# First dilated group by tiles of 128 queries and 256 keys, values in short steps

## The chip, the cores and the metric

The kernel runs on the 8 cores of one Trainium2 chip, in one launch. Each core computes one quarter of one of two sequences (cores 0 to 3 the first, 4 to 7 the second), with no exchange between cores. The metric is the device time of the slowest core.

## The reference

Two layers over 512 tokens of width 1024, for two inputs. The first layer (A) holds what is changed: attention of eight heads of width 128 in three dilated groups, each with its own q, k and v, joined by a softmax over the groups' sums, and gated; beside it a memory attention of four heads. The second layer (B) is a gated linear attention.

```python
DIL_GROUPS = ((128, 1), (512, 4), (2048, 16))
...
    valid = (jnp.abs(delta) <= C) & (key_pos >= 0) & (key_pos < S)
    s = jnp.where(valid[None, :, :, None], s + bias[None, None, None], NEG)
    m = jnp.max(s, axis=-1, keepdims=True)
    p = jnp.exp(s - m)
    l = jnp.sum(p, axis=-1, keepdims=True)
    o = jnp.einsum('bnrhij,bnjrhe->bnirhe', (p / l).astype(v.dtype), vn)
    lse = (m + jnp.log(l))[..., 0]
...
    wts = jax.nn.softmax(jnp.stack(lses, 0), axis=0)
    o = jnp.sum(wts[..., None] * jnp.stack(outs, 0).astype(F32), axis=0)
```

With C = 64, a query of the first group sees keys at most 64 tokens away; in the second at most 64 steps of 4 tokens, in the third keys 16 tokens apart. So 128 queries in a row need 256 keys of the first group.

## The kernel before

One list, STEPS, gives the order of work (program_steps). Every engine runs through it in order and does its share of each step; semaphores join them. A core computes all 512 tokens of layer A.

Every large product is made of three matmuls (three, L381 to L383): operands are split into a high and a low part of the fp32r format, and high x high, high x low and low x high are added. ScalarE writes each weight part's high half (w_hi, L935), VectorE its low half (w_lo, L1240). A unit (kinds gate, qm and qk) computes two column blocks of 128 by a scheme with seven products over half the rows and columns instead of eight: A11, SUM21, DIFF, CROSS, FALL, A12, A22. Each is one step of twelve matmuls over 256 columns. DIFF, FALL and A22 add onto the bank of A11, so TensorE must wait until the result before them has been read from it: by ScalarE (product, L956) for A11, SUM21, DIFF and A22, by VectorE (product, L1247, sum at L1256) for CROSS, FALL and A12. Four of the seven weight blocks are sums that GpSimd forms in w_raw (sum_weights, L640), a ring of 6144 columns that SyncE fills by DMA; a slot is filled when the parts that lay there have their low halves (RAW_AFTER). parts_by_step plans at which step each part is split (MAKE_AHEAD), up to 3072 columns ahead of its use; ScalarE and VectorE do this at the end of the step.

The tokens of layer A are ordered by residue modulo 4. For each head h there are four steps v (24 matmuls each over 384 columns: the values of the three groups for 128 tokens), then 3 x 7 products for q and k of the groups. Between them stand the attention steps of the head before:
- S (four): scores of one residue against all 512 keys of group 0 (banks 2), and 128 keys each of groups 1 and 2 in fp32 (bank 3). VectorE adds the bias and takes the minimum (L1457, L1459, L1462), ScalarE takes the exponential over 768 columns (L944), VectorE scales by the sum's reciprocal (L1319, L1321).
- T (four): six transposes of 128 x 128 (L776) into banks 4 and 5, which ScalarE copies to pT (L1089, L1090).
- PV: values times probabilities in fp32, four matmuls over 512 columns (L781) and eight over 128 (L785); each leaves two records. VectorE multiplies by the gate (L1478).

q and k of group 0 are split at the first v step of the next head (ScalarE L1037, VectorE L1416). After unit (h, 2) GpSimd halves the bias for the next head (L656), once the score minima of the head before are done. Head 7's attention stands among the products of gate units 2 and 3. After the attention follow the output product (wout), whose sum with x is L1490, and layer B.

## Time and profile before

| | |
|---|---|
| Median of 3 runs | 966.95 us (966.53 to 967.17) |
| Profiled execution, slowest core (3) | span 960.4 us |
| All cores of it | 938.9 to 960.4 us |
| PE / DVE / ACT / POOL busy | 885.9 / 592.4 / 470.2 / 254.5 us |
| Dilated stage (heads 0 to 7) | some 139 to 690 us |

The span is 6.6 us below the median. Engines: PE is TensorE (PEld its weight loads), DVE VectorE, ACT ScalarE, POOL GpSimd, SP SyncE. L12 is line 12 of the kernel. A row's releaser ("<-") is what ended the idle time before an instruction. Durations of matmuls overlap, so their cost is read from start to start. The granted clock of TensorE is a share of 2.4 GHz.

### The profile page before, as it was taken

Reading aid. Unit: us, or ns where it says so; the run is one execution under the profiler, and the core shown is the slowest. Engines: PE = TensorE matmul, PEld = TensorE weight load, DVE = VectorE, ACT = ScalarE, POOL = GpSimd, SP = SyncE. Lnnn points to the kernel's source line nnn. Section 1 sums busy time; section 2 is a strip of 40 time slices with the busy share of each in tenths; the row PEclk is TensorE's granted clock in tenths of the full one; section 3 lists DMA queues with packets and bytes.
Section 4 is the critical chain, followed back from the end, with each engine's and each line's share of the span. In section 5 each row is a group of like instructions: output and inputs, shape, how many; then the busy total and the mean of one; then the engine's idle time right before and its main releaser. Section 6 shows DMA issues by size and latency. Waiting matters only on the chain.

```text
span 960.4 us, 14175 instructions; the slowest of 8 cores (938.9 to 960.4 us)
## 1 busy us (share of the span) xinstructions
PE 885.9 (92%) x5394; PEld 793.7 (83%) x5394; DVE 592.4 (62%) x1029; ACT 470.2 (49%) x926; POOL 254.5 (26%) x151
## 2 busy tenths in 40 slices
PE   2779999999999999999999999999899989999985
PEld 0569988989899889898999989998688866888764
DVE  2977633654766566656665676667764555466965
ACT  3655434544535436344454454544743445436664
POOL 1534120410642534517325264263000100000000
PEclk9787888889999999999999999999999999999988
DMA  9122431121131131221322123121732541224562
GB/s 270 45 88 88 130 112 67 56 77 67 56 121 45 34 143 56 88 77 35 121 76 79 45 78 125 41 88 40 246 111 88 170 169 66 66 88 154 187 195 100
DMA packets 22123, 95.72 MB, mean 100 GB/s; under 512 B 2532, under 2 KB 2548, under 8 KB 21672
## 3 DMA queue, kind: packets, MB, share of 16 engines
q1 hardware_dynamic: 20304, 87.04, 26.8%
q0 software_dynamic: 1664, 7.49, 2.4%
q8 instruction: 44, 0.72, 0.3%
q10 hardware_dynamic: 88, 0.28, 0.1%
q14 instruction: 23, 0.19, 0.1%
HBM read 94.28 MB, written 0.52 MB: 99 GB/s over the span
## 4 chain that ended last, share of the span: by engine, by line
PE 69%; DVE 15%; ACT 6%; issue 5%; DMA 4%; POOL 1%; ACTq 0%; SPq 0%; DVEq 0%; POOLq 0%
PE bank L381 20%; PE bank L383 19%; PE bank L382 19%; DVE w_lo L1240 6%; PE bank L781 3%; DMA w_raw<-in_weights 3%; ACT w_hi L935 2%; PE bank L776 2%; PE bank L785 1%; POOL w_raw L640 1%; DMA b_wg<-in_wg 1%; PE bank L770 1%; PE bank L809 1%; PE bank L797 1%; DVE y L1300 1%
## 5 line engine op out<-in xcount | busy, mean ns | idle before, releaser
L1240 DVE TENSOR_TENSOR w_lo<-w_raw,w_hi 128x512 fp32r<-128x512 f32 (+1 forms) x396 | 342.6, 894 | 166.9 <-ACT w_hi L935 165.1
L640 POOL TENSOR_TENSOR w_raw<-w_raw 128x512 f32<-128x512 f32 x120 | 189.8, 1592 | 379.9 <-DVE w_lo L1240 251.0
L935 ACT ACTIVATE w_hi<-w_raw 128x512 fp32r<-128x512 f32 (+1 forms) x396 | 239.3, 642 | 86.6 <-POOL w_raw L640 58.8
L381 PE MATMUL bank<-t_hi,w_hi 128*128 128x256 f32 x480 | 142.1, 296 | 11.3 <-DVE qk L1256 7.2
L381 PE MATMUL bank<-w_hi,h_hi 128*128 128x384 f32 (+1 forms) x392 | 146.5, 374 | 6.3 <-DVE w_lo L1240 3.4
L382 PE MATMUL bank<-w_lo,h_hi 128*128 128x384 f32 (+1 forms) x392 | 141.4, 361 | 0.0
L383 PE MATMUL bank<-w_hi,h_lo 128*128 128x384 f32 (+1 forms) x392 | 141.3, 361 | 0.0
L383 PE MATMUL bank<-t_hi,w_lo 128*128 128x256 f32 x480 | 138.6, 289 | 0.0
L382 PE MATMUL bank<-t_lo,w_hi 128*128 128x256 f32 x480 | 138.5, 289 | 0.0
L381 PE MATMUL bank<-h_hi,w_hi 128*128 128x256 f32 (+1 forms) x400 | 123.7, 309 | 15.4 <-DVE h_lo L1305 8.4
L382 PE MATMUL bank<-h_lo,w_hi 128*128 128x256 f32 (+1 forms) x400 | 120.9, 302 | 0.0
L383 PE MATMUL bank<-h_hi,w_lo 128*128 128x256 f32 (+1 forms) x400 | 120.8, 302 | 0.0
L381 PEld LDWEIGHTS bank<-t_hi,w_hi 128*128 128x128 f32 x480 | 95.4, 199 | 14.3 <-DVE qk L1256 9.0
L381 PEld LDWEIGHTS bank<-h_hi,w_hi 128*128 128x128 f32 x400 | 80.2, 200 | 20.1 <-DVE h_lo L1305 10.2
L382 PEld LDWEIGHTS bank<-t_lo,w_hi 128*128 128x128 f32 x480 | 95.5, 199 | 0.1
L383 PEld LDWEIGHTS bank<-t_hi,w_lo 128*128 128x128 f32 x480 | 95.5, 199 | 0.0
L381 PEld LDWEIGHTS bank<-w_hi,h_hi 128*128 128x128 f32 x392 | 75.8, 193 | 14.8 <-issue 7.3
L382 PEld LDWEIGHTS bank<-h_lo,w_hi 128*128 128x128 f32 x400 | 80.3, 201 | 1.8
L383 PEld LDWEIGHTS bank<-h_hi,w_lo 128*128 128x128 f32 x400 | 80.0, 200 | 2.0
L382 PEld LDWEIGHTS bank<-w_lo,h_hi 128*128 128x128 f32 x392 | 76.1, 194 | 5.5 <-issue 0.3
L383 PEld LDWEIGHTS bank<-w_hi,h_lo 128*128 128x128 f32 x392 | 75.8, 193 | 5.8
L976 ACT ACTIVATE qk<-bank 128x256 f32<-128x256 f32 x96 | 36.7, 383 | 85.9 <-PE bank L383 85.9
(281 smaller groups left out, 1299.4 us busy)
## 6 DMA issues: line engine op xcount, KB each, us to landing
w_raw<-in_weights SPq DMA_DIRECT2D x83, 512.0 KB, 4.6
w_raw<-in_weights SPq DMA_DIRECT2D x52, 768.0 KB, 4.8
y<-in_xT SPq DMA_DIRECT2D x4, 512.0 KB, 9.3
y<-in_mT POOLq DMA_DIRECT2D x2, 1024.0 KB, 8.9
x<-in_xN POOLq DMA_DIRECT2D x4, 512.0 KB, 7.9
bias<-in_bias POOLq DMA_DIRECT2D x1, 1152.0 KB, 18.3
b_later<-in_later POOLq DMA_DIRECT2D x1, 576.0 KB, 4.6
b_masks<-in_masks POOLq DMA_DIRECT2D x1, 512.0 KB, 5.8
```

The costliest lines, as they stand in the source:

```text
L381: pe.matmul(out, a[0], b[0], start=first, stop=False, skip_group_check=True)
L382: pe.matmul(out, a[0], b[1], start=False, stop=False, skip_group_check=True)
L383: return pe.matmul(out, a[1], b[0], start=False, stop=last, skip_group_check=True)
L640: pool.tensor_tensor(out, a, b, op).then_inc(sum_done, 1)
L770: mm = pe.matmul(bank[3][:, (g - 1) * P:g * P], qk[:, 2 * g, q], qk[:, 2 * g + 1, q], start=(g == 1), stop=(g == 2), skip_group_check=True)
L776: mm = pe.transpose(bank[4 + c // 4][:, c % 4 * P:(c % 4 + 1) * P], p[r % 2][:, c * P:(c + 1) * P], ident[:])
L781: pe.matmul(z[:], v[hd % 2][:, r, 0:HD], pT0[:, r, :], start=(r == 0), stop=False, skip_group_check=True)
L785: mm = pe.matmul(z[:, q], v[hd % 2][:, r, g * HD:(g + 1) * HD], pT12[:, g - 1, q], start=False, stop=(r == NT - 1 and g == 2), skip_group_ ...
L797: mm = pe.matmul(z[:, t * NMEM:(t + 1) * NMEM], qm[:, hd, tok:tok + P], kmT[:, hd, :], start=(t == 0), stop=(t == 1), skip_group_check=True)
L935: act.activation(w_hi[:, PART_PLACE[k]:PART_PLACE[k] + PART_SIZE[k]], raw_part(k), ACT.Copy).then_inc(hi_done, 1)
L976: act.activation(out, bank[b][:, 0:width], func, **kw).then_inc(free[b], 1)
L1240: dve.tensor_tensor(w_lo[:, c], raw_part(k), w_hi[:, c].bitcast(F32), ALU.subtract).then_inc(lo_done, 1)
```

## The change

The first group's queries are taken in four tiles of 128 neighbouring tokens against 256 keys (a k row of 512 + 128 columns, q and k in the natural order of tokens), beside 128 queries of one residue against 128 keys of groups 1 and 2. A tile's score bank holds both halves, 256 columns each, one bank for each S step (2 and 4 in turn, shared with T). As the two halves of one tile belong to different queries, each half has its own minimum and sum, and the halves of one token, which lie in the same block of 32 partitions of two tiles, are joined: join_lows takes the smaller minimum, ScalarE the exponential of the gap, join_sums adds the weighted sums and forms a factor for each half, which scales it before the transpose. q and k of group 0 are split already in their own head (ScalarE after DIFF of group 1, VectorE after CROSS of group 1), and the queries of groups 1 and 2 are copied into their blocks by ScalarE (move_queries).

Values become steps of 24 matmuls over 256 columns with two weight rows each: v0 holds group 0's values of two heads, v12 those of groups 1 and 2 of one head, its tokens taken with a stride of 4. They add up in banks 3 and 5 over four steps, at the products of VALUE_TURNS; a step's weight parts are 2 x 256 columns. The attention steps stand at fixed products of the next head (attention_turns), and the memory attention's, one for each product, in head 0. By the planner's unchanged rules every step of a head, but for S and T, now splits one part; the low half of part (h, 1, A22) is made at the value step of turn 9, and the second slot of unit (h, 2) is filled after it. The bias has 2048 columns instead of 2304; its halving by GpSimd and the sums of weights are unchanged in code. Products of groups 1 and 2 write their k rows in residue order, PV writes every fourth column of its bank, and wout's sum needs no reordering.

```diff
+VALUE_TURNS = (2, 5, 9, 12, 16, 19)
+LOWEST, WEIGHTS, SUMMED = range(3)
+def join_turns(e):
+    return (8, 9, 10) if e < DIL_HEADS - 1 else (6, 7, 8)
+def attention_turns(e):
+    scores, turned = ((1, 3, 5, 7), (13, 14, 15, 16)) if e < DIL_HEADS - 1 else ((1, 2, 3, 4), (10, 11, 12, 14))
+    turns = {at: [("S", u)] for u, at in enumerate(scores)}
+    for u, at in enumerate(turned):
+        turns[at] = [("T", u)]
+    return {**turns, 18: [("PV",)]}
...
+    for h in range(DIL_HEADS + 1):
+        if h < DIL_HEADS:
+            products = [p for g in range(NG) for p in unit("qk", h, g)]
+            keys, residues = [("v0", h // 2, s) for s in range(NT)], [("v12", h, s) for s in range(NT)]
+            values = dict(zip(VALUE_TURNS, keys[2:] + residues if h % 2 else residues + keys[:2]))
+        else:
+            products, values = unit("gate", 2) + unit("gate", 3), {}
+        for i, product in enumerate(products):
+            steps += memory[i:i + 1] if h == 0 else []
+            steps += [(kind, h - 1, *rest) for kind, *rest in attention_turns(h - 1).get(i, [])] if h > 0 else []
+            steps += [values[i]] if i in values else []
+            steps.append(product)
+    steps += [("T", DIL_HEADS - 1, NT - 1), ("PV", DIL_HEADS - 1)]
...
-    if kind == "v":
-        return [("v", step[1], i) for i in range(2)]
+    if kind in VALUES:
+        return [(kind, step[1], step[2] // 2)]
...
-        return "a_win", range(KC // 2 * key[2], KC // 2 * (key[2] + 1)), [((3 * g + 2) * DIL_W + key[1] * HD, HD) for g in range(NG)]
+    if kind in VALUES:
+        cols = [(2, 2 * key[1]), (2, 2 * key[1] + 1)] if kind == "v0" else [(5, key[1]), (8, key[1])]
+        return "a_win", range(4 * key[2], 4 * key[2] + 4), [(c * DIL_W + h * HD, HD) for c, h in cols]
...
-    return {P: 4, VW: 2, 512: 1}[slot_width(key)]
+    return {P: 4, 2 * P: 2, 512: 1}[slot_width(key)]
...
+    if kind in ("S", "T"):
+        return [(2, 4)[step[2] % 2]]
+    if kind in VALUES:
+        return [3, 5]
...
-                elif kind == "v":
-                    tok = step[2] * P
-                    for key in slots_of(step):
-                        for k, w in zip(slot_source(key)[1], weights(key)):
-                            mm = three(pe, z[:, 0:VW], [a[:, k, tok:tok + P] for a in h], w, k == 0, k == KC - 1)
+                elif kind in VALUES:
+                    of, home = split_part(parts_of(step)[0]), banks_of(first_of(step))
+                    for i in range(2):
+                        k = 2 * step[2] + i
+                        for at in range(NT):
+                            tokens = slice(at * P, (at + 1) * P) if kind == "v0" else slice(at, at + RES * (P - 1) + 1, RES)
+                            out = bank[home[at // 2]][:, at % 2 * 2 * HD:(at % 2 + 1) * 2 * HD]
+                            mm = three(pe, out, [a[:, k, tokens] for a in h], [a[:, i, :] for a in of], k == 0 and at % 2 == 0,
+                                       k == KC - 1 and at % 2 == 1)
                 elif kind == "S":
-                    _, hd, r = step
-                    if r == 0:
+                    _, hd, u = step
+                    if u == 0:
                         for j in (CROSS, A12, A22):
                             moved(pe, ("qk", hd, NG - 1, j))
                         pe.wait_ge(qkl_done, hd + 1)
-                    q = slice(r * P, (r + 1) * P)
-                    three(pe, bank[2][:], [a[:, 0, q] for a in (qk_hi, qk_lo)], [a[:, 1, :] for a in (qk_hi, qk_lo)], True, True)
+                        pe.wait_ge(q12_done, 2 * (hd + 1))
+                    three(pe, z[:, 0:2 * P], [a[:, u * P:(u + 1) * P] for a in (q_hi, q_lo)],
+                          [a[:, u * P:(u + 2) * P] for a in (k_hi, k_lo)], True, False)
                     for g in (1, 2):
-                        mm = pe.matmul(bank[3][:, (g - 1) * P:g * P], qk[:, 2 * g, q], qk[:, 2 * g + 1, q], start=(g == 1),
-                                       stop=(g == 2), skip_group_check=True)
+                        mm = pe.matmul(z[:, (g + 1) * P:(g + 2) * P], q12[:, g - 1, u * P:(u + 1) * P], k12[:, g - 1, u * P:(u + 1) * P],
+                                       start=False, stop=(g == 2), skip_group_check=True)
                 elif kind == "T":
-                    _, hd, r = step
-                    pe.wait_ge(p_ready, NT * hd + r + 1)
-                    for c in range(6):
-                        mm = pe.transpose(bank[4 + c // 4][:, c % 4 * P:(c % 4 + 1) * P], p[r % 2][:, c * P:(c + 1) * P], ident[:])
+                    _, hd, u = step
+                    pe.wait_ge(p_ready, NT * hd + u + 1)
+                    for i, c in enumerate([1, 0, 2, 3] if u == NT - 1 else range(NT)):
+                        mm = pe.transpose(z[:, i * P:(i + 1) * P], p[:, u, c * P:(c + 1) * P], ident[:])
...
+                    for w in range(NT):
+                        out = strided(z[:], 0, ((NT - 1) * P, 2), (1, P)) if w == 0 else z[:, (w - 1) * P:(w + 1) * P]
+                        pe.matmul(out, v0[:, w, e * HD:(e + 1) * HD], pT0[:, w * 2 * P:(w + 1) * 2 * P], start=(w == 0), stop=False,
+                                  skip_group_check=True)
                     for r in range(NT):
                         for g in (1, 2):
-                            q = slice(r * P, (r + 1) * P)
-                            mm = pe.matmul(z[:, q], v[hd % 2][:, r, g * HD:(g + 1) * HD], pT12[:, g - 1, q], start=False,
+                            mm = pe.matmul(z[:, r:SEQ:RES], v12[:, e, r, (g - 1) * HD:g * HD], pT12[:, g - 1, r * P:(r + 1) * P], start=False,
                                            stop=(r == NT - 1 and g == 2), skip_group_check=True)
...
-            def exp_scores(hd, r):
-                act.wait_ge(neg_done, NT * hd + r + 1)
-                act.activation(p[r % 2][:], p[r % 2][:], ACT.Exp, scale=-1.0, bias=nm[:, r % 2, 0:1],
-                               accum_out=l[:, r % 2, 0:1]).then_inc(exp_done, 1)
+            def exp_scores(hd, u):
+                act.wait_ge(neg_done, NT * hd + u + 1)
+                moved(act, ("S", hd, u))
+                for g in range(2):
+                    c = p[:, u, g * 2 * P:(g + 1) * 2 * P]
+                    e = act.activation(c, c, ACT.Exp, scale=-1.0, bias=low_s[:, g, u:u + 1], accum_out=sum_s[:, g, u:u + 1])
+                e.then_inc(exp_done, 1)
...
+                if step[0] == "qk" and step[2:] == (2, A11):
+                    act.wait_ge(qkl_done, step[1] + 1)
+                elif step[0] == "qk" and step[1] > 0 and step[2:] == (0, A11):
+                    act.wait_ge(q12_done, 2 * step[1])
+                act.activation(out, half_of(step, out, bs[0]), ACT.Copy).then_inc(free[bs[0]], 1)
...
+            def move_queries(hd, g):
+                for j in (CROSS, FALL, A12, A22):
+                    moved(act, ("qk", hd, g, j))
+                for u in range(NT):
+                    x = act.activation(tile_home(q12[:, g - 1, :], u, 0, P), tile_tokens(query_rows(g), u), ACT.Copy)
+                x.then_inc(q12_done, 1)
...
+                if turn_of(step) is not None and turn_of(step)[1] == 0:
+                    move_queries(turn_of(step)[0], 2)
...
+                if n > 0 and STEPS[n - 1][0] == "S":
+                    exp_scores(*STEPS[n - 1][1:])
+                if joins(step, WEIGHTS) is not None:
+                    act.wait_ge(gap_done, joins(step, WEIGHTS) + 1)
+                    act.activation(part_s, part_s, ACT.Exp).then_inc(weigh_done, 1)
+                if step[0] == "qk" and step[2:] == (2, SUM21):
+                    move_queries(step[1], 1)
+                if step[0] == "qk" and step[2:] == (1, DIFF):
+                    hd = step[1]
+                    if hd > 0:
+                        after(act, ("S", hd - 1, NT - 1))
+                    for j in (CROSS, FALL, A12, A22):
+                        moved(act, ("qk", hd, 0, j))
+                    for u in range(NT):
+                        act.activation(tile_home(q_hi[:], u, u * P, 0), tile_tokens(query_rows(0), u), ACT.Copy)
+                    act.activation(k_hi[:, 0:SEQ], qk[:, 1, :], ACT.Copy)
+                    act.activation(k_hi[:, SEQ:], qk[:, 1, 0:P], ACT.Copy).then_inc(qkh_done, 1)
                 highs(MAKE_AHEAD[n])
...
-            def scale_probs(hd, r):
-                dve.wait_ge(exp_done, NT * hd + r + 1)
-                own.add(dve.reciprocal(rl[:, r % 2, 0:1], l[:, r % 2, 0:1]))
+            def join_lows(hd):
+                dve.wait_ge(exp_done, NT * (hd + 1))
+                for b in range(NT):
+                    own.add(dve.tensor_tensor(block_of(best_s, b), block_of(low_s, b), same_token(low_s, b), ALU.min))
                 own.wait()
-                dve.tensor_scalar(p[r % 2][:], p[r % 2][:], rl[:, r % 2, 0:1], None, ALU.mult).then_inc(p_ready, 1)
+                dve.tensor_tensor(part_s, best_s, low_s, ALU.subtract).then_inc(gap_done, 1)
+            def join_sums(hd):
+                dve.wait_ge(weigh_done, hd + 1)
+                own.add(dve.tensor_tensor(sum_s, sum_s, part_s, ALU.mult))
+                own.wait()
+                for b in range(NT):
+                    own.add(dve.tensor_tensor(block_of(all_s, b), block_of(sum_s, b), same_token(sum_s, b), ALU.add))
+                own.wait()
+                own.add(dve.reciprocal(all_s, all_s))
+                own.wait()
+                own.add(dve.tensor_tensor(factor_s, all_s, part_s, ALU.mult))
+                own.wait()
+            def scale_probs(hd, tiles):
+                for u in tiles:
+                    for g in range(2):
+                        c = p[:, u, g * 2 * P:(g + 1) * 2 * P]
+                        x = dve.tensor_scalar(c, c, factor_s[:, g, u:u + 1], None, ALU.mult)
+                    x.then_inc(p_ready, 1)
...
+                    for g in range(2):
+                        c = slice(g * 2 * P, (g + 1) * 2 * P)
+                        x = dve.tensor_tensor_reduce(p[:, u, c], bank[bs[0]][:, c], bias[:, u * SEQ + g * 2 * P:u * SEQ + (g + 1) * 2 * P],
+                                                     -SCALE, 3e38, ALU.add, ALU.min, low_s[:, g, u:u + 1])
+                        x.then_inc((neg_done, free[bs[0]])[g], 1)
...
+                if step[0] == "qk" and step[2:] == (1, CROSS):
+                    dve.wait_ge(qkh_done, step[1] + 1)
+                    for u in range(NT):
+                        dve.tensor_tensor(tile_home(q_lo[:], u, u * P, 0), tile_tokens(query_rows(0), u),
+                                          tile_home(q_hi[:], u, u * P, 0).bitcast(F32), ALU.subtract)
+                    dve.tensor_tensor(k_lo[:, 0:SEQ], qk[:, 1, :], k_hi[:, 0:SEQ].bitcast(F32), ALU.subtract)
+                    dve.tensor_tensor(k_lo[:, SEQ:], qk[:, 1, 0:P], k_hi[:, SEQ:].bitcast(F32), ALU.subtract).then_inc(qkl_done, 1)
+                if joins(step, LOWEST) is not None:
+                    join_lows(joins(step, LOWEST))
                 lows(MAKE_AHEAD[n])
-                if n > 0 and STEPS[n - 1][0] == "S" and not later_exp(STEPS[n - 1]):
-                    scale_probs(*STEPS[n - 1][1:])
+                if joins(step, SUMMED) is not None:
+                    join_sums(joins(step, SUMMED))
+                    scale_probs(joins(step, SUMMED), range(0, 2))
+                if joins(step, SUMMED, 1) is not None:
+                    scale_probs(joins(step, SUMMED, 1), range(2, NT))
```

## Rows read from the trace of the kernel before

**Rows 1.** Table by stretches, one head: stretch, length, busy us (count) of each engine, granted clock.

```profile
411.00:473.00 62.00, 60.62 (x429) 57.39 (x428) 39.01 (x70) 28.66 (x57) 25.41 (x14) 1.00 0.22 77
```

**Rows 2.** Waits of TensorE, 233.5 to 660 us: in total, times, longest.

```profile
PE bank L381 <- DVE qk L1256: 7.0, 8, 1.0
PE bank L381 <- DVE small L1459: 4.0, 4, 1.2
PE bank L381 <- DVE qk_lo L1416: 3.6, 7, 0.9
```

**Rows 3.** Timeline of TensorE, three stretches: start us, us, what.

```profile
402.98 0.28 PE L383 MATMUL bank<-t_hi,w_lo 128*128 128x256 f32 x1
403.10 0.34 PE L381 MATMUL bank<-w_hi,h_hi 128*128 128x384 f32 x1
...
407.10 0.34 PE L383 MATMUL bank<-w_hi,h_lo 128*128 128x384 f32 x1
...
408.62 0.39 PE L382 MATMUL bank<-qk_lo,qk_hi 128*128 128x512 f32 x1
408.85 0.40 PE L383 MATMUL bank<-qk_hi,qk_lo 128*128 128x512 f32 x1
...
426.42 0.82 PE L776 MATMUL bank<-ident,p 128*128 128x128 f32 x6
427.00 0.36 PE L381 MATMUL bank<-h_hi,w_hi 128*128 128x256 f32 x1
...
446.87 3.60 PE L781 MATMUL bank<-pT,v 128*128 128x512 f32 x8
450.31 1.95 PE L785 MATMUL bank<-pT,v 128*128 128x128 f32 x16
452.01 0.36 PE L381 MATMUL bank<-h_hi,w_hi 128*128 128x256 f32 x1
```

**Rows 4.** Groups of VectorE by shape: busy us, mean ns.

```profile
L1478 DVE TENSOR_TENSOR y<-y,bank 128x512 f32<-128x512 f32 x8 | 5.5, 688 | 20.3 <-PE bank L785 20.3
L1490 DVE TENSOR_TENSOR x<-x,bank 128x512 f32<-128x512 f32 x8 | 5.5, 686 | 25.6 <-PE bank L383 25.6
```

**Rows 5.** Groups of ScalarE by shape: busy us, mean ns.

```profile
L935 ACT ACTIVATE w_hi<-w_raw 128x512 fp32r<-128x512 f32 x364 | 213.3, 625 | 72.9 <-POOL w_raw L640 58.8 <-DMA w_raw<-in_weights 11.9 <-PE bank L383 2.1
L976 ACT ACTIVATE qk<-bank 128x256 f32<-128x256 f32 x96 | 36.7, 383 | 85.9 <-PE bank L383 85.9
```

**Rows 6.** Timeline of VectorE, 441.5 to 456 us.

```profile
441.59 0.69 DVE L1240 TENSOR_TENSOR w_lo<-w_raw,w_hi 128x512 fp32r<-128x512 f32 x1 [0.75 <-ACT w_hi L935]
...
446.00 0.41 DVE L1256 TENSOR_TENSOR qk<-qk,bank 128x256 f32<-128x256 f32 x1
446.34 1.44 DVE L1240 TENSOR_TENSOR w_lo<-w_raw,w_hi 128x512 fp32r<-128x512 f32 x1
...
454.06 1.38 DVE L1240 TENSOR_TENSOR w_lo<-w_raw,w_hi 128x512 fp32r<-128x512 f32 x1
```

**Rows 7.** Lines of VectorE one by one: count, ns min/median/max.

```profile
L1462 DVE TENSOR_TENSOR small<-small x32: 158/160/1232, 225.9 to 678.1; 128x1 f32<-128x1 f32 x32
...
L1331 DVE TENSOR_SCALAR p<-p,small x16: 346/352/1376, 151.8 to 206.8; 128x256 f32<-128x256 f32 x16
...
L1416 DVE TENSOR_TENSOR qk_lo<-qk,qk_hi x8: 1225/2236/2304, 218.1 to 653.6; 128x1024 fp32r<-128x1024 f32 x8
```

**Rows 8.** Line of the weight transfers: us from issue to landing.

```profile
DMA to landing us min/median/max: 3.5/4.7/21.9
```

**Rows 9.** Timeline of GpSimd, 401 to 475 us.

```profile
442.46 6.45 POOL L640 TENSOR_TENSOR w_raw<-w_raw 128x512 f32<-128x512 f32 x4 [4.22 <-DVE w_lo L1240]
448.88 6.47 POOL L656 TENSOR_SCALAR bias<-bias 128x2304 f32<-128x2304 f32 x1
```

**Rows 10.** Table by stretches around a wait of TensorE; PEclk is the granted clock.

```profile
769.70:773.20 3.50, 0.15 (x2) 0.07 (x1) 2.14 (x4) 1.52 (x4) 0.00 (x0) 1.00 0.28 110
...
775.00:778.40 3.40, 3.40 (x10) 2.63 (x10) 2.83 (x5) 0.63 (x1) 0.00 (x0) 0.56 0.69 163
```

272 lines of the change are left out of this document (139 added, 133 removed).

## The prediction

> **What bounds the kernel now.** I read the table by stretches first: in a head of the dilated stage (62 us each at full clock) TensorE is busy for 60.6 us, VectorE for 39, ScalarE for 29 and GpSimd for 25 [rows 1]. So TensorE sets the pace, and a column taken from it counts in full as long as no wait replaces it. The waits come next: from 233.5 to 660 us TensorE waited 14.6 us in all, for the sums of the products, the score minima and the split of q and k, all of them VectorE's [rows 2]. VectorE is thus not full, but it is in order, and a few of its results are what TensorE waits for. The third view is the timeline, for the step from one matmul to the next: the durations of matmuls overlap and are no cost.
>
> **What the change takes from TensorE.** Steps from start to start [rows 3]: 0.120 us for 256 columns; 0.174 us for 384 (23 steps from 403.10 to 407.10); 0.23 us for 512 of the split format; 0.58 us for the six transposes of one tile; 3.44 us for the eight passes over 512 fp32 columns of PV and 1.70 us for its sixteen short ones. For each head:
> - Scores: 12 matmuls of 512 columns become 256, 12 x 0.115 = -1.4 us. The fp32 scores of groups 1 and 2 stay.
> - Transposes: 24 become 16, 8 x 0.097 = -0.8 us.
> - PV: four fp32 matmuls over 512 columns become 256 each, -1.7 us.
> - Values: 96 matmuls of 384 (16.7 us) become 144 of 256 (17.3 us), +0.6 us. The columns are the same; the fixed 13 ns of each matmul are paid more often.
> That is -3.3 us for a head, -26 us for eight.
>
> **Strided operands.** No row shows TensorE reading its stationary operand every fourth element (v12, 96 loads for a head) or writing every fourth PSUM column (16 passes for a head). From below the price is nothing. From above it is a doubled step: 16 x 0.106 x 8 = +14 us for the writes, and 96 x 0.12 x 8 = +92 us for the loads. The nearest rows are VectorE's: it reads a bank with an innermost stride in 0.686 us (L1490) and in order in 0.688 us (L1478) [rows 4]. I take nothing, and leave the upper end to a rival. The Trainium skill (PSUM — Partial Sum Buffer, Specifications) says of PSUM's 8-byte lines that "any non-contiguous AP slows matmuls significantly". By that rule the writes cost part of the 14 us; the rows on VectorE don't show such a price.
>
> **Waits that go.** Scores move from between the value blocks to among the next head's products, long after q and k are split, and their banks alternate. I drop the 14.6 us of [rows 2]. The minima over two halves replace one over 512 and one over 256 columns, off TensorE's path.
>
> **Waits that come: the first score step.** At product 0 ScalarE must move group 2's queries before S(0) may run. After the previous product ends: its copy (0.4 us), one w_hi (0.63), four copies of 128 columns. A copy of 256 takes 0.383 us and one of 512 0.625 [rows 5]; carried on, 128 takes some 0.27. Result at 0.2 + 0.4 + 0.63 + 1.1 = 2.4 us; TensorE is there after one product, 1.44 us. +1.0 us for each of seven heads, +7 us. Behind these four copies stands only the next product's copy, which has another product of slack.
>
> **Waits that come: the first transpose.** This is where the forecast is decided. Count from the end of S(3), before product 7. TensorE then has six products (12 x 0.120 each) and two value steps (24 x 0.120) before T(0): it arrives at 14.4 us. T(0) needs joined probabilities. Follow the engines:
> - ScalarE: the exponentials, then one w_hi for each step. After product 9 (DIFF, ends at 7.2): its copy to 7.8, the weights' exponential to 8.0, then q_hi in four copies and k_hi in two (0.63 + 0.28) to 10.1, and only then the w_hi of part (2,A11), to 10.7.
> - VectorE is in order: at step 9 it waits for that w_hi. After it come the CROSS sum, six subtractions for q_lo and k_lo, one w_lo, then join_sums (seven 8-column operations) and the scaling of tile 0. By itself, with 0.28 carried on for 128 columns and 0.16 for 8: w_lo 0.69 (11.4), 0.41 (11.8), 4 x 0.28 + 0.69 + 0.28 (13.9), 0.69 (14.6), 1.4 (16.0), 2 x 0.35 (16.7) [rows 6, 7]. Already 2.3 us late. Then tile 1 and only then the FALL sum, which product 13 (A22) needs: +0.7 us more.
> - GpSimd runs into it. The order of slots and parts (the change) puts the second transfer of unit (h,2) behind w_lo of part (1,A22): from slot (h,1,1) to slot (h,2,1) lie just the 6144 columns of the ring. That part is split at the value step before DIFF, done at about 7. The landing takes at least 3.5 us [rows 8]. So GpSimd's four sums start at about 10.7, last 6.5 us, and the halving of the bias follows without a gap, 6.47 us before and 2048/2304 of that, 5.75 us, now [rows 9]: GpSimd is busy from 10.7 to about 23.
>
> What GpSimd does to VectorE is in the rows. While GpSimd sums, a w_lo takes 1.44 us instead of 0.69, one for each GpSimd operation; a sum that reads PSUM keeps its 0.41 us [rows 6]. A single-column subtraction between two SBUF tiles took 1.232 us once, median 0.160; a scaling 1.376, median 0.352; the q and k split mostly 2.24 us, at best 1.23 [rows 7]. So an operation of any size waits for the GpSimd operation in progress, and then GpSimd takes its turn. For the long halving: a w_lo that started 5.18 us into it ended 0.09 us after it, 1.38 us long [rows 6, 9]. In the kernel before nearly all of this operation lies over PV, where VectorE waits for TensorE anyway. That cover is gone. The Trainium skill (SBUF — State Buffer, SBUF: two separate sides) calls the pair of ports that VectorE and GpSimd share an exclusive lock, held for the whole instruction; the trace agrees with that for the sums, and for the halving only its end is seen.
>
> VectorE's w_lo slips through after the first sum (12.3), the CROSS sum follows (12.7), one subtraction goes after each other sum (to 17.5), and the rest stands behind the halving until about 22.5. Then 1.2 us of subtractions, 0.69, 1.4 and 0.7: T(0) can start at 26.5, some 12 us late; with one or two small operations more slipping through, 25. I take 12 us with A22's extra 0.6, for heads 1 to 7: +84 us.
>
> **The clock.** After 3.5 us in which TensorE was busy for 0.15 us, the granted clock was 0.56 from 775.0 to 778.4 us, nearly all of it at the lower level of 1.2 GHz [rows 10]. That is 1.5 us lost. Seven waits longer than this one cost at least this and at most twice it: I take 2 us each, +14 us.
>
> **The sum.** Against the profiled span of 960.4 us: -26 - 15 + 7 + 84 + 14 = +64, so 1024.4 us. The median of the three runs is 6.6 us above this span; with that the forecast is 1031 us, from 1010 (waits of 9 us) to 1055 (waits of 13.5, and the PSUM writes). Weight splitting, copies and transfers keep their volume, and GpSimd, ScalarE and VectorE stay under 45 us in a head.
>
> **Rivals.**
> - GpSimd's sums hold VectorE up, the halving doesn't (only its end is in evidence). Waits of 16.7 + 4 x 1.1 - 14.4 = 6.7 us: 960.4 - 26 - 15 + 7 + 47 + 12 = 985, with 6.6 us 992 us. Chance 0.15.
> - Faster: VectorE's chain and GpSimd's unit don't meet, because the transfer lands later than the subtractions and the small operations slip through, or the unit runs ahead of them. The price at T(0) and A22 is then 2.3 + 0.7 = 3 us, seven times 21: 947, and up to 12 us of lower clock, so 953 to 965, say 956 us. The gains are 34 us; it decides at a wait of about 4 us for each head, with its share of the clock. For it speaks that VectorE has 20 us free in every head; against it, that GpSimd has nothing that holds its five operations apart. Chance 0.21.
> - Strided loads are slow: any of the above plus 50 us or more, 1080 us. Chance 0.07. The Trainium skill (SBUF — State Buffer, Specifications) has lines of 16 bytes that need two hits each for full bandwidth; by that rule every such load would pay, and no row here shows one.
> - The change gives back just what it takes: 0.03.
>
> **How the numbers follow.** The forecast has 0.5, what lies between it and the 992 us case 0.04. The range is 954 to 1055 us: it leaves out the strided case and the better part of the faster one. A measurement of this kernel can tell 0.2% (2 us) from no change. Faster 0.21, same 0.03, slower 0.76.
>
> **What would show it.** T(0) of heads 0 to 6: a wait of some 12 us before the first transpose, ended by the scaling, with GpSimd's halving over VectorE's small operations just before. A wait of 7 says the halving doesn't block; of 3, that the units don't meet. Value steps of 24 x 0.120 us and passes of 0.106 us would clear the strides. The forecast is wrong if the fourth sum and the halving lie outside the stretch from CROSS to T(0).

## The result and the profile after

After the change the kernel takes 1062.38 us (median; from 1060.91 to 1062.92), against 966.95 before: a ratio of 1.099, 95% interval 1.098 to 1.101. It is 95 us slower. The forecast was 1031 us with a range up to 1055: the right side, 31 us short, and outside the range.

In most executions of this study some cores, of either kernel, run stretches of 40 to 160 us at a granted clock of 0.81, most of them ahead of the heads or behind them; so times are those of the executions that these disturbed least, and beside them stands the **cycle**, from T(0) of one head to T(0) of the next. Before it is 61.4 us in most heads; after, it alternates between 69 and 80, 74.2 on average.

The page of the kernel after, engines and two groups:

```profile
span 1060.5 us, 15194 instructions; the slowest of 8 cores (1044.4 to 1060.5 us)
PE 951.3 (90%) x5714; PEld 879.5 (83%) x5714; DVE 590.1 (56%) x1157; ACT 497.7 (47%) x1134; POOL 228.1 (22%) x151
L713 POOL TENSOR_TENSOR w_raw<-w_raw 128x512 f32<-128x512 f32 x120 | 170.9, 1434 | 498.0 <-DMA w_raw<-in_weights 446.9
L415 PEld LDWEIGHTS bank<-w_hi,h_hi 128*128 128x128 f32 x520 | 135.2, 260 | 15.9 <-issue 9.0
L415 PEld LDWEIGHTS bank<-t_hi,w_hi 128*128 128x128 f32 x480 | 96.6, 201 | 9.2 <-DVE qm L1374 4.9
```

GpSimd now waits for transfers, as forecast. The last two rows are the surprise. They are loads of the stationary operand, which is named last: loading h_hi, as the value steps do, takes 260 ns in the mean, and loading w_hi, in the products with t, takes 201. The stretches (three cycles; columns as in [rows 1]):

```profile
349.40:418.60 69.20, 63.33 (x465) 62.70 (x465) 39.40 (x85) 32.27 (x83) 22.44 (x13) 0.97 0.20 69
418.60:498.70 80.10, 75.35 (x464) 74.68 (x464) 37.74 (x85) 32.98 (x85) 22.41 (x13) 0.96 0.17 60
498.70:567.40 68.70, 63.62 (x465) 62.85 (x466) 38.54 (x85) 32.18 (x83) 22.47 (x13) 0.98 0.20 70
```

Against [rows 1] VectorE has the work it had, ScalarE 3.8 us more and GpSimd 3 us less, all far from full; TensorE is busy for 67.4 us on average in place of 60.6. So more than half of the loss is TensorE's own. Its timeline shows where, in a value step of v12 between two products (as [rows 3]):

```profile
477.54 0.28 PE L416 MATMUL bank<-t_lo,w_hi 128*128 128x256 f32 x1
477.65 0.28 PE L417 MATMUL bank<-t_hi,w_lo 128*128 128x256 f32 x1
477.77 0.39 PE L415 MATMUL bank<-w_hi,h_hi 128*128 128x256 f32 x1
478.00 0.40 PE L416 MATMUL bank<-w_lo,h_hi 128*128 128x256 f32 x1
...
483.14 0.40 PE L417 MATMUL bank<-w_hi,h_lo 128*128 128x256 f32 x1
483.37 0.28 PE L415 MATMUL bank<-t_hi,w_hi 128*128 128x256 f32 x1
```

From 477.77 to 483.37 are 24 steps of 0.233 us; the products before and behind step at 0.120. Only v12 reads its stationary operand every fourth element; v0 steps at 0.120. That is 0.113 x 96 = 10.9 us a head, 87 us in eight. The writes of PV to every fourth PSUM column, and a v0 step, in the same timeline:

```profile
514.24 1.95 PE L867 MATMUL bank<-pT,v 128*128 128x128 f32 x16
515.94 0.36 PE L415 MATMUL bank<-t_hi,w_hi 128*128 128x256 f32 x1
...
517.46 0.28 PE L415 MATMUL bank<-w_hi,h_hi 128*128 128x256 f32 x1
517.58 0.28 PE L416 MATMUL bank<-w_lo,h_hi 128*128 128x256 f32 x1
```

The waits of TensorE, 233 to 720 us (as [rows 2]):

```profile
PE bank L853 <- DVE p L1461: 29.5, 7, 4.9
PE bank L415 <- ACT q L1109: 5.6, 6, 0.9
```

T(0) waits 4.2 us a head, not 12, and S(0) 0.9 us as forecast. The three old waits of [rows 2] are gone. VectorE and GpSimd ahead of T(0) at 498.74:

```profile
488.08 1.66 DVE L1358 TENSOR_TENSOR w_lo<-w_raw,w_hi 128x512 fp32r<-128x512 f32 x1 [6.89 <-ACT w_hi L1017]
489.66 0.41 DVE L1374 TENSOR_TENSOR qk<-qk,bank 128x256 f32<-128x256 f32 x1
490.00 5.27 DVE L1756 TENSOR_TENSOR q_lo<-qk,q_hi 128x128 fp32r<-128x128 f32 x4
495.18 0.69 DVE L1758 TENSOR_TENSOR k_lo<-qk,k_hi 128x512 fp32r<-128x512 f32 x1
...
497.98 1.14 DVE L1461 TENSOR_SCALAR p<-p,small 128x256 f32<-128x256 f32 x4
```
```profile
485.03 5.85 POOL L713 TENSOR_TENSOR w_raw<-w_raw 128x512 f32<-128x512 f32 x4 [17.61 <-DMA w_raw<-in_weights]
490.85 5.40 POOL L729 TENSOR_SCALAR bias<-bias 128x2048 f32<-128x2048 f32 x1
```

The order is the forecast's, but three of the four sums are over before the CROSS sum at 489.66, and the halving holds VectorE up for 3.4 us only (one q_lo took 3.72 us where 0.37 is usual): k_lo, at 495.18, runs free while GpSimd is still at the halving until 496.25.

The clock, 499.9 to 503.4, right behind the wait:

```profile
499.90:503.40 3.50, 3.50 (x20) 3.50 (x20) 2.75 (x9) 1.32 (x5) 0.00 (x0) 0.56 0.00 0
```

Behind five of the seven waits this is 3.4 us at 1.2 GHz, 1.7 us lost; around the two longest, of 4.9 us, it is 6.9 us. That is some 13 us in all.

### The profile page after: what moved, and what is told of

Read it like the earlier page. It is cut to its first block, busy times and chain, and to the rows that moved or that the text cites. A ratio compares the mean times of both kernels' runs of the same rounds, so it can differ in the third digit from the quotient of the medians.

```text
span 1060.5 us, 15194 instructions; the slowest of 8 cores (1044.4 to 1060.5 us)
## 1 busy us (share of the span) xinstructions
PE 951.3 (90%) x5714; PEld 879.5 (83%) x5714; DVE 590.1 (56%) x1157; ACT 497.7 (47%) x1134; POOL 228.1 (22%) x151
## 4 chain that ended last, share of the span: by engine, by line
PE 69%; DVE 16%; ACT 6%; issue 5%; DMA 4%; POOL 0%; ACTq 0%; SPq 0%; DVEq 0%; POOLq 0%
PE bank L415 20%; PE bank L416 20%; PE bank L417 20%; DVE q_lo L1756 4%; DVE w_lo L1358 3%; PE bank L853 2%; DMA y<-in_xT 2%; ACT w_hi L1017 1%; PE bank L867 1%; PE bank L863 1%; DMA b_wg<-in_wg 1%; PE bank L847 1%; ACT q L1109 1%; DMA w_raw<-in_weights 1%; DVE k_lo L1758 1%
## 5 line engine op out<-in xcount | busy, mean ns | idle before, releaser
L1358 DVE TENSOR_TENSOR w_lo<-w_raw,w_hi 128x512 fp32r<-128x512 f32 x412 | 314.7, 790 | 354.5 <-ACT w_hi L1017 354.2
L713 POOL TENSOR_TENSOR w_raw<-w_raw 128x512 f32<-128x512 f32 x120 | 170.9, 1434 | 498.0 <-DMA w_raw<-in_weights 446.9
L1017 ACT ACTIVATE w_hi<-w_raw 128x512 fp32r<-128x512 f32 x412 | 240.6, 625 | 62.0 <-POOL w_raw L713 42.5
L415 PE MATMUL bank<-w_hi,h_hi 128*128 128x256 f32 (+1 forms) x520 | 197.3, 380 | 7.4 <-DVE w_lo L1358 5.1
L416 PE MATMUL bank<-w_lo,h_hi 128*128 128x256 f32 (+1 forms) x520 | 192.5, 370 | 0.0
L417 PE MATMUL bank<-w_hi,h_lo 128*128 128x256 f32 (+1 forms) x520 | 192.4, 370 | 0.0
L415 PEld LDWEIGHTS bank<-w_hi,h_hi 128*128 128x128 f32 x520 | 135.2, 260 | 15.9 <-issue 9.0
L416 PEld LDWEIGHTS bank<-w_lo,h_hi 128*128 128x128 f32 x520 | 135.9, 261 | 5.9 <-issue 0.8
L417 PEld LDWEIGHTS bank<-w_hi,h_lo 128*128 128x128 f32 x520 | 135.6, 261 | 6.0
L1054 ACT ACTIVATE qk<-bank 128x256 f32<-128x256 f32 x64 | 24.4, 382 | 116.9 <-PE bank L417 116.0
```

The lines of the kernel that those rows point to most:

```text
L415: pe.matmul(out, a[0], b[0], start=first, stop=False, skip_group_check=True)
L416: pe.matmul(out, a[0], b[1], start=False, stop=False, skip_group_check=True)
L417: return pe.matmul(out, a[1], b[0], start=False, stop=last, skip_group_check=True)
L713: pool.tensor_tensor(out, a, b, op).then_inc(sum_done, 1)
L1017: act.activation(w_hi[:, PART_PLACE[k]:PART_PLACE[k] + PART_SIZE[k]], raw_part(k), ACT.Copy).then_inc(hi_done, 1)
L1054: act.activation(out, half_of(step, out, bs[0]), ACT.Copy).then_inc(free[bs[0]], 1)
```

## Experiments

There are two theories to begin with. L: the strided loads cost 87 us, and by stretching the value steps they cover part of VectorE's lateness. W: the forecast's, that the wait at T(0) is the loss.

**contig: the stride away**

```diff
-tokens = slice(at * P, (at + 1) * P) if kind == "v0" else slice(at, at + RES * (P - 1) + 1, RES)
+tokens = slice(at * P, (at + 1) * P)
```

> The changed kernel with one edit: the value steps of groups 1 and 2 take their stationary operand in order (128 neighbouring tokens) in place of every fourth. Counts, shapes and order are the same; the values of groups 1 and 2 are those of other tokens, so that part of the output is not the reference's. Theory (the strided load costs 0.113 us for each of 768 matmuls, and the long value steps hide part of VectorE's chain ahead of the first transpose): the step falls from 0.233 to 0.120 us, -87 us; the value step before product 12 gets 2.7 us shorter, so the wait at T(0) grows from 4 to 6.7 us in each head, +21 us: 996 us (985 to 1010). Rival (the forecast's chain was right, the slow loads only cover it): the wait grows to 12 us: 1035 us. Rival (the step is not set by the load): the time stays at 1062.

Measured: steps of 0.120 us, a cycle of 68.3, and 989.6 to 1001.0 us of span on cores 2 to 5, which have no long stretch at 0.81 (the slowest core, with two, has 1028). The waits (core 4):

```profile
PE bank L853 <- DVE p L1461: 64.1, 8, 9.1
PE bank L415 <- ACT q L1109: 6.5, 7, 0.9
```

L holds: some 60 us go on like cores, as no core after had such a stretch either. W is the smaller part, 29.5 us of waits and their share of the clock. The other 27 come back, as T(0) now waits 8.9 us in seven heads (8.0 with the last one), more than the 6.7 I expected. One head of contig, VectorE, GpSimd and T(0):

```profile
448.63 0.41 DVE L1374 TENSOR_TENSOR qk<-qk,bank 128x256 f32<-128x256 f32 x1
448.96 2.92 DVE L1756 TENSOR_TENSOR q_lo<-qk,q_hi 128x128 fp32r<-128x128 f32 x4
451.81 1.71 DVE L1758 TENSOR_TENSOR k_lo<-qk,k_hi 128x512 fp32r<-128x512 f32 x1
453.44 1.35 DVE L1759 TENSOR_TENSOR k_lo<-qk,k_hi 128x128 fp32r<-128x128 f32 x1
454.71 4.12 DVE L1358 TENSOR_TENSOR w_lo<-w_raw,w_hi 128x512 fp32r<-128x512 f32 x1
```
```profile
448.28 6.36 POOL L713 TENSOR_TENSOR w_raw<-w_raw 128x512 f32<-128x512 f32 x4 [12.61 <-DMA w_raw<-in_weights]
454.61 5.40 POOL L729 TENSOR_SCALAR bias<-bias 128x2048 f32<-128x2048 f32 x1
```
```profile
460.90 1.09 PE L853 MATMUL bank<-ident,p 128*128 128x128 f32 x4 [8.79 <-DVE p L1461]
```

Without the slow step the whole of GpSimd's unit lies over VectorE's chain: 2.7 us of cover are gone, and the sums, tied to their transfer, now begin with the CROSS sum (0.4 us ahead of it) and not 4.6 us ahead.

**late: the halving behind the sums of the next head's first unit**

```diff
 for g in range(NG):
     sum_weights("qk", h, g)
+    if g == 0 and h >= 2:
+        halve(h - 1)
-if h >= 1:
-    pool.wait_ge(neg_done, NT * h)
-    need(pool, bias_next, h - 1)
-    pool.tensor_scalar(bias[:], bias[:], 0.5, None, ALU.mult).then_inc(bias_next, 1)
```

> The changed kernel, with GpSimd's halving of the bias moved from behind the sums of unit (h,2) to behind those of unit (h+1,0), where VectorE has no transpose waiting. The trace of the changed kernel has a q_lo of 3.72 us under the halving in place of 0.37, just before the join. Theory (the halving holds VectorE for 3.4 us): the wait at T(0) falls from 4 us to about 0.5, -24 us, and the clock's dips after it go, -12 us: 1026 us (1018 to 1040). Rival (only the four sums hold VectorE up; the long q_lo is a chance meeting): 1060 us. Rival (the halving holds up something as urgent in its new place): 1050 to 1065 us.

Measured: 1035.1 and 1035.5 us. The waits (core 5):

```profile
PE bank L857 <- DVE p L1465: 10.1, 7, 4.7
```

T(0) waits 0.9 us in six heads, 4.7 in the last, whose halving had to stay; the dips of the clock are gone in these six. The first five cycles average 70.6 us, 75.5 before the edit (both core 5). The halving held VectorE up.

**contig_late: both edits, of contig and of late**

> Both edits: stationary operands in order as in contig (other tokens in the values of groups 1 and 2), and GpSimd's halving of the bias moved as in late. Theory: from contig's 996 us the 3.4 us of the halving go in each of seven heads and the clock's dips with part of them: 965 us (955 to 980). Rival (GpSimd's four sums and the join's own length are the wait, not the halving): 990 us or more.

Measured: a cycle of 66.7 us, 979 to 992 us on cores 2 to 5, which have no long stretch at 0.81. That lies between theory and rival. The waits (core 4):

```profile
PE bank L857 <- DVE p L1465: 42.8, 8, 8.8
```

In the six heads whose halving moved, T(0) still waits 5.3 us, 3.5 less than in contig. The rest is not the halving's.

**contig_late_small: the length of the sums**

```diff
-pool.tensor_tensor(out, a, b, op)
+pool.tensor_tensor(*[x[:, 0:16] if key[0] == "qk" and key[2] == 2 else x for x in (out, a, b)], op)
```

> contig_late with GpSimd's four sums of each unit (h,2) over 16 of their 512 columns (the weights of these products are wrong in the rest, beside the other tokens of contig); their order and their waits are the same. Theory (the 5.4 us at T(0) in contig_late are the length of the four sums): T(0) waits under 1.5 us. Rival (it is the count of operations or VectorE's own chain): 4 us or more.

The waits (core 2):

```profile
PE bank L857 <- DVE p L1465: 17.0, 8, 5.0
```

In the same six heads T(0) waits 1.6 us, just above what the theory allowed: 3.7 of the 5.3 us were the sums'. The rest goes with VectorE's own chain, by elimination. The cycles are 59.3 to 66.1 us long, so other delays come and go.

**before_strided: the stride alone, in the kernel before**

```diff
-tok = step[2] * P
+tok = slice(step[2], step[2] + RES * (P - 1) + 1, RES)
```

> The kernel before with one edit: the stationary operand of its value steps (768 matmuls of 384 columns, 0.174 us each) is read every fourth element in place of in order (other tokens in the values, so the output is not the reference's). Theory A (the load of a strided operand takes 0.233 us and a matmul of fewer columns waits for it): the step becomes 0.233 us, 768 x 0.059 = +45 us, 1012 us. Theory B (the stride adds its own 0.113 us to every matmul, whatever it streams): 0.287 us a step, +87 us, 1054 us. Theory C (the slow step has to do with the 256 columns, the half banks or the token order, not with the load): 967 us.

Its values, too, are of other tokens. Measured: 1017.7, 1018.6 and 1017.1 us against 964 to 967, a cycle of 66.5 in place of 61.4, and the steps of 384 columns (core 5):

```profile
240.45 0.39 PE L382 MATMUL bank<-w_lo,h_hi 128*128 128x384 f32 x1
240.68 0.39 PE L383 MATMUL bank<-w_hi,h_lo 128*128 128x384 f32 x1
```

Theory A: 0.23 us, not 0.174 and not 0.287. The strided load has a length of its own, and a matmul pays what it is shorter than that.

**stride2 and moving4: which stride, which side**

```diff
 stride2:  slice(at % 2 + at // 2 * 256, at % 2 + at // 2 * 256 + 255, 2)   for v12
 moving4:  quarter(): strided(a[:, k * KC // 2:(k + 1) * KC // 2, :], i, (HALF, KC // 2), (RES, HALF)) for a in h
```

> The changed kernel, with every second element in place of every fourth in the stationary operand of v12 (8 bytes from one to the next in place of 16; other tokens in the values). Theory A (what counts is how many elements a 16-byte line yields: two are enough, one is not): the step is 0.120 us as in order, and the time about that of contig. Theory B (any stride costs the same): 0.233 us, 1062 us. Theory C (the price grows with the stride): some 0.15 to 0.18 us, 1000 to 1040 us.

> The changed kernel, with the moving operand of three of the seven products of each unit (A11, CROSS, A12: 36 matmuls of 256 columns a unit, 1080 in all; bank<-h_hi,w_hi in the trace) read every fourth element, 16 bytes apart, so these products are of other data. Theory A (only the weight load is slow on a stride; the moving side has the time): the step stays 0.120 us, 1062 us. Theory B (both sides read SBUF alike): 0.233 us, 1080 x 0.113 = +122 us, 1184 us.

Both kernels compute other values. stride2 steps at 0.120 us and has contig's cycle (68.1 us) and wait (8.0): theory A. moving4 steps at 0.233 us in the products whose moving operand is strided, and takes 1125.6 us in its one execution: theory B. Timelines of both (moving4 first):

```profile
302.75 0.42 PE L416 MATMUL bank<-h_lo,w_hi 128*128 128x256 f32 x1
302.99 0.42 PE L417 MATMUL bank<-h_hi,w_lo 128*128 128x256 f32 x1
```
```profile
300.06 0.28 PE L416 MATMUL bank<-w_lo,h_hi 128*128 128x256 f32 x1
300.18 0.28 PE L417 MATMUL bank<-w_hi,h_lo 128*128 128x256 f32 x1
```

moving4 also has 63 us, not 122, over the changed kernel: its T(0) waits only 8.7 us in seven heads, in place of 29.5, and its mean granted clock is 0.97 to 0.98, in place of 0.94 to 0.96, which by estimate is worth some 25 us of its span. The slower TensorE is, the less it waits.

**Can the change pay? turned, and eight that move the wait**

contig computes other values, so it shows a cost and no way out. From here on a cycle is the mean of a core's first five, and the number given is the median of the eight cores: before 61.7 us, after 75.3. turned makes v12 without a strided load:

```diff
+for g in range(2):
+    mm = three(pe, bank[home[g]][:], [a[:, i, g * HD:(g + 1) * HD] for a in of], [a[:, k, :] for a in h], ...)
 ...
+mm = pe.transpose(bank[banks_of(step)[r // 2]][:, at:at + P], turned(step[1], g)[:, r * P:(r + 1) * P], ident[:])
```

contig_late_split is contig_late with q_lo and k_lo split later, which turned has too:

```diff
-if step[0] == "qk" and step[2:] == (1, CROSS):      (ahead of the join)
+if step[0] == "qk" and step[2:] == (1, A12):        (behind the scaling of tiles 2 and 3)
     dve.wait_ge(qkh_done, step[1] + 1)
```

> contig_late with one more edit: VectorE's six subtractions for q_lo and k_lo move from behind the CROSS sum (before the join) to behind the A12 sum (after the scaling of all tiles). Other tokens stand in the values of groups 1 and 2. In contig_late these six took 5.7 us under GpSimd's four sums, and T(0) waited 5.4 us in each head. Theory: the scaling no longer stands behind them, the wait goes to under 1 us, and with it the clock's dips of 7 us at 0.5 in each head: a cycle from T(0) to T(0) of 59 us in place of 66.5, 928 us of span on the cores with no long stretch at 0.81 (920 to 945). Rival (the sums hold the join and the scaling up just as long): a cycle of 64 to 66 us, 965 to 980.

> A version with nothing left out: late, the later split of contig_late_split, and the values of groups 1 and 2 made as v^T (their weights are the stationary operand, 48 matmuls of 512 columns a head, h in order as the moving one), copied by ScalarE into residue order, and turned by eight transposes a head. No stationary operand is strided. TensorE: 48 x 0.23 + 8 x 0.11 = 11.9 us a head in place of 64 x 0 + 96 x 0.233 = 22.4 us. Theory: within 5 us of contig_late_split (933 us of span on undisturbed cores, some 3% under the kernel before). Rival (two more copies of ScalarE a head and the new waits for the turn eat it): 950 to 975 us, no better than before.

Both theories miss. contig_late_split comes out at its rival: T(0) waits some 4.3 us in six heads, a cycle of 65.2. turned has a cycle of 64.5 us and a ratio of 1.031 (1.025 to 1.036), so it is as good as contig_late_split but 3% slower than before. The waits of turned (core 0), and VectorE ahead of its T(0) at 381.9:

```profile
PE bank L876 <- DVE p L1493: 36.9, 8, 9.3
```
```profile
376.43 1.29 DVE L1390 TENSOR_TENSOR w_lo<-w_raw,w_hi 128x512 fp32r<-128x512 f32 x1 [1.58 <-ACT w_hi L1040]
377.64 1.22 DVE L1478 TENSOR_TENSOR small<-small 128x8 f32<-128x8 f32 x1
378.90 1.76 DVE L1481 TENSOR_TENSOR small<-small 32x8 f32<-32x8 f32 x4
```

Taking the subtractions out took only some 1.1 us off the wait. The w_lo next in line comes after the first of the four sums (GpSimd sums from 374.44 to 380.07), and the join's small operations, 0.16 us each by themselves, then pass one or two for each sum. From here each kernel has one more move:

turned_join puts the join ahead of that w_lo:

```diff
-lows(MAKE_AHEAD[n])
 if joins(step, SUMMED) is not None:
     join_sums(joins(step, SUMMED))
     scale_probs(joins(step, SUMMED), range(0, 2))
+lows(MAKE_AHEAD[n])
```

> turned, with one edit: VectorE joins and scales ahead of the w_lo that follows the CROSS sum, not behind it. In turned that w_lo waited for the first of GpSimd's four sums, 1.6 us, and then one operation of VectorE went after each sum. Theory (what holds VectorE is the number of operations that meet the four sums, two for each sum; the join has seven and the scaling four): the wait at T(0) shrinks by 1 us of 4.1, a cycle from T(0) to T(0) of 63.4 us in place of 64.5: 0.7% under turned, 1.02 of the kernel before. Rival (the w_lo's wait for ScalarE was the whole hold-up): the wait goes, 59 to 60 us a cycle, 0.97 of before.

Ratio 1.030 (1.022 to 1.038). T(0) waits 2.5 to 3.0 us in six heads, in place of 4.1 to 4.4, as the theory had it; but the cycle, 64.1 us, is only 0.4 below turned's, and no gain shows in the times.

turned_join_t15 also moves T and PV, and strided_join_t15 has the same moves with the change's own strided values:

```diff
-(1, 3, 5, 7), (13, 14, 15, 16)        PV before 18
+(1, 3, 5, 7), (15, 16, 17, 18)        PV before 20
```

> turned_join, with the transposes of T before products 15 to 18 in place of 13 to 16, and PV before product 20 in place of 18: 2.9 us more of TensorE's own work ahead of T(0). Nothing is left out. Theory (a wait of 3 us is covered by 2.9 us of products, and the clock's dip after it goes too): T(0) waits under 0.5 us, a cycle of 59 us: 935 us of span on undisturbed cores, 0.97 of the kernel before. Rival (VectorE's and GpSimd's work moves along with the products, so the wait comes back at the new place or as one on the weights): 62 us or more a cycle, 0.99 to 1.02.

> The same moves of turned_join_t15 with the strided stationary operand of the changed kernel (its values as it makes them, nothing left out). Theory (the strided loads are a cost of TensorE itself, 10.9 us a head, that no order of the other engines touches): with T(0)'s waits gone, a cycle of 68.5 to 69 us, 9.5 us more than turned_join_t15; 75 us over it in all, 1.05 of the kernel before. Rival (the loads are slow only where something else runs beside them): under 66 us a cycle.

turned_join_t15 fell to its rival: 1.046 (1.040 to 1.051), 64.7 us. T(0) no longer waits, but (core 0)

```profile
PE bank L416 <- DVE k L1406: 34.2, 7, 9.2
```

product A22 does, for the bank that the FALL sum frees, and VectorE has the FALL sum behind the scaling. strided_join_t15: 1.066 (1.057 to 1.074), 69.2 us, near what was expected for itself, but its cycle is only 4.6 us over turned_join_t15's: A22 waits there once, 3.5 us (core 0), so its slow steps cover that wait. With T(0) and A22 all but free its cycle is still 7.5 us over the kernel before: the 10.9 us of the strided loads alone outweigh what the change gains.

turned_gated (T before 13 to 16 again) and contig_gated hold GpSimd back:

```diff
 for g in range(NG):
+    if g == 2 and h > 0:
+        pool.wait_ge(p_ready, NT * (h - 1) + 2)
     sum_weights("qk", h, g)
```

> turned_join (transposes before products 13 to 16), with one more wait: GpSimd starts its four sums for unit (h,2) only when the probabilities of tiles 0 and 1 are scaled. Nothing is left out. Theory (the sums are what holds the join up): from the CROSS sum to the scaled tile 0 VectorE needs 2 us, T(0) waits under 0.5 us, and the sums, 5.8 us, run while TensorE turns and multiplies; product 15, the first to need one, waits 0 to 1 us. A cycle of 58 to 60 us: 0.97 to 0.99 of the kernel before. Rival (the sums come too late for product 15, whose weights need the sum, a w_hi and a w_lo under the next sum): a wait of 4 us or more there, no gain on turned_join.

> contig (other tokens in the values of groups 1 and 2) with the same wait of GpSimd's and the join ahead of the w_lo; the halving still follows the sums, q_lo and k_lo are still split ahead of the join. Theory (GpSimd is the cause of the 8.9 us at T(0) in contig): six subtractions of 2.2 us, the join of 1.3 and the scaling of 0.7 after CROSS, T(0) waits 1 to 2 us; a cycle of 60 to 62 us in place of 68.3. Rival (VectorE's own work is too much ahead of T(0)): the wait stays above 5 us. Rival (the late sums or the halving now hold up product 15): a new wait of 4 us or more there.

turned_gated: 1.023 (1.021 to 1.025), 63.3 us; from the CROSS sum to the scaled tile 0 now 2.3 us, T(0) free in most heads, and up to 2.8 us at A22. contig_gated: 1.058, 69.6 us, no better than contig. T(0) waits 1.0 us, as the theory had it, but A22 waits 3.4 us and a later transpose 2.3 to 3.2 (core 6): in kind its second rival, though not at product 15.

turned_gated2 moves this gate behind the FALL sum and scales all tiles at once:

```diff
-        pool.wait_ge(p_ready, NT * (h - 1) + 2)
+        moved(pool, ("qk", h, 1, FALL))
-LOOK = 3072
+LOOK = 2560
```

> turned_gated with GpSimd's gate moved on to the FALL sum of unit (h,1) (in place of the scaling of tile 1), all four tiles scaled ahead of the w_lo's, and weights split five parts ahead in place of six, so that no w_lo that needs a sum stands before the FALL sum. Nothing is left out. In turned_gated the wait had moved to product A22, 2.76 us a head behind the FALL sum. Theory (each wait is VectorE's, from an operation of its that meets the sums; with these behind the FALL sum none is left): the wait at A22 goes, a cycle of 59 to 60 us, 0.98 to 1.00 of the kernel before. Rival (what was hidden is late once more, now as the w_lo of product 15 or 16, behind sums that start 1.7 us later and under the six subtractions): 62 to 64 us a cycle, 1.02 to 1.03.

968.7, 969.2 and 973.3 us; the one comparable execution of before beside it has 969.0, and five beside the next kernel have 953.5 to 964.2. The cycle is 61.7 us, as before the change. T(0) and A22 hardly wait any more; most of what is left is ScalarE's (core 7):

```profile
PE bank L416 <- ACT q L1134: 12.1, 7, 3.6
PE bank L860 <- ACT v L1202: 6.1, 3, 2.1
PE bank L878 <- ACT pT L1223: 5.5, 4, 1.5
```

turned_final moves work of ScalarE:

```diff
-rearrange("p (r i) -> p i r", r=RES), bank[b][:].rearrange("p (i r) -> p i r", r=RES)
+rearrange("p (r i) -> p r i", r=RES), bank[b][:].rearrange("p (i r) -> p r i", r=RES)
-(1, 3, 5, 7), (13, 14, 15, 16)
+(2, 3, 5, 7), (13, 14, 15, 16)
```

> turned_gated2 with three small moves; nothing is left out. ScalarE copies v^T from the bank with the stride on the reading side and writes in order (in turned_gated2 it wrote with a stride, 1.11 us for 512 columns where a copy in order takes 0.60); its turn comes one product later; S(0) stands before product 2 in place of 1, so that the move of the queries, 0.9 to 3.6 us late in each head, is hidden. Theory: the copy takes 0.6 to 0.7 us and the waits on ScalarE (some 20 us in seven heads) go: a cycle of 59 us in place of 61 to 62, 1.5 to 2% under turned_gated2, 0.98 to 0.985 of the kernel before. Rival (a wait goes to the next operation, as in the kernels so far: S(0) after S(0) comes S(1), one product later): under 0.5%, 0.995 to 1.00 of before.

1.013 (1.006 to 1.021), 61.8 us. The copy did fall from 1.11 to 0.59 us (turned_gated2 first):

```profile
L1202 ACT ACTIVATE v<-bank x16: 1038/1108/1170, 180.8 to 652.9; 128x512 f32<-128x512 f32 x16
L1202 ACT ACTIVATE v<-bank x16: 578/593/601, 191.0 to 657.3; 128x512 f32<-128x512 f32 x16
```

The waits moved on, to the copies of pT (9.3 us) and of v (6.8): the rival in kind, and no gain at all in size. So the change was brought to within about 1% of the kernel before, and no version here beats that. Whether one would, with ScalarE's work re-ordered too, stays open.

## Why the forecast missed

- **What the change takes from TensorE**: as forecast. PV's sixteen short passes, with every fourth PSUM column, last 1.95 us as in [rows 3]; v0's 24 matmuls of 256 step at 0.120.
- **Strided operands** is the step that failed: "I take nothing". The loads cost 0.113 x 768 = 87 us, just under the upper bound of 92. The writes did cost nothing, so the rule that the prediction quotes from the Trainium skill (PSUM — Partial Sum Buffer, Specifications) did not show in these passes (16 in 1.95 us, as before). The nearest rows were VectorE's [rows 4], and they say nothing of TensorE, whose step has no slack of 0.11 us at 256 columns. A question between 0 and 92 us that no row answers deserved a far larger chance than the 0.07 of its rival, which named this cause at 1080 us, and the range had to reach that case. The Trainium skill (SBUF — State Buffer, Specifications), with its 16-byte lines and two hits each, gave the rival: stride2 (two elements to a line, a step of 0.120 us) and the changed kernel (one, 0.233) agree with it.
- **Waits that go**: gone. **The first score step**: 1.0 forecast, 0.9 measured.
- **The first transpose**: the mechanism was right and its size was not: 12 us forecast, 4.2 measured, 29 us in seven heads in place of 84. contig, the kernel that the forecast had in mind, gives 8.9. There TensorE arrives 3.1 us behind the CROSS sum, 1.7 forecast, and tile 0 is ready 11.9 us behind it, 13.8 forecast: the halving holds VectorE for 3.4 of its 5.4 us, not to its end, so the lock for the whole instruction that the prediction takes from the Trainium skill (SBUF — State Buffer, SBUF: two separate sides) does not show here. (The prediction also overstates how the kernel before was covered: PV, from 446.87 to 452.01, lies over 3.1 of the halving's 6.5 us [rows 3, 9].) The other 4.7 us were covered by the slow value steps.
- **The clock**: 14 us forecast, 13 measured behind these waits.
- **The sum with the measured terms**: 960.4 - 26 - 15 + 6 + 29 + 13 + 87 = 1054, of a span of 1060.5. That close a fit is partly luck. Core 3 of the kernel before ran 135 us at 0.81 ahead of T(0) of head 0, which starts there at 233.6 us and at 221.1 to 222.9 on cores 4 to 7, which had no such stretch; nor had any core after, where none at 0.81 is longer than 15 us. So the base holds some 11 us that are not in the time after, and some 17 us are without a term, not 6. Of these 7 lie in waits outside the head cycles (4.4 before the memory heads' values are multiplied, 2.8 before one of the late gates' products), which the forecast had not looked at; the rest stays open. The two misses, +87 and -55, partly cancel, and not by chance: the slow loads cover the wait.

## What to carry over

Before an operand's stride changes on TensorE, price the load against the step it must hide in: at fp32 a 16-byte stride made it 0.23 us, and a matmul of 256 or 384 columns shows it whole or in part, while one of 512 takes 0.23 us by itself [rows 3] (that one was not tried). An operation of VectorE that TensorE waits for should not stand where GpSimd's next unit can land: count both the sums and what is queued ahead. And where two late chains run side by side, removing one delay returns only what the other does not take: of the 87 us that contig took out, 27 came back as a wait.

## What the runs showed of the hardware

- With a stationary fp32 operand read at a stride of 8 bytes TensorE steps as in order (0.120 us for 256 columns), and at 16 bytes at 0.233, for 256 and for 384 columns; with the moving operand at 16 bytes it steps at 0.233 as well. A moving operand at 8 bytes was not tried.
- PSUM at a 16-byte stride costs TensorE's writes nothing (16 passes of 128 in 1.95 us) and ScalarE's reads nothing (0.59 us for 512 columns, where a copy in order takes 0.60); ScalarE's writes to SBUF with every next element 512 bytes away took 1.11 us.
- GpSimd's halving of 2048 columns took 5.40 us and held VectorE's SBUF operations for about 3.4 us of it, in the changed kernel and in contig (a w_lo of 4.12 us in place of 0.69). In the kernel before, a w_lo that started 5.18 us into a halving of 6.47 was held to its end [rows 6, 9], so when such an operation lets VectorE pass is not settled.
